# Summing the Hyena filters' absolute values: token tiles added on GpSimd, one TensorE sum per item

## The edit

GpSimd adds the larger values of an item's tiles 1 to 3 (or tile 1 alone) into the buffer of tile 0, one addition after another, each as soon as VectorE has made that tile's larger values and the addition before is done. TensorE waits for the last addition of the item and then makes one matmul with the matrix of ones in place of one per tile. In all there are 16 additions of 128 x 512 float32 on GpSimd, and 8 matmuls in place of 24. The place of `add_up` in TensorE's order, and all other instructions, stay as they were.

```diff
--- before.py
+++ after.py
@@ -2525,6 +2525,7 @@
         "taps_ready", "taps_absolute", "taps_larger", "first_tap_cleared", "rows_padded"))
     cos_full, cos_free, sin_full, sin_free, copied, made = (k.named(s) for s in (
         "cos_full", "cos_free", "sin_full", "sin_free", "odd_copied", "spectrum_made"))
+    summed = k.named("taps_summed")
     u = [k.uses.copy() for _ in range(3)]
     with ExitStack() as ctx:
         z, angle, whole, hid = (k.sb(f"f_{s}", TOK, ctx) for s in ("z", "angle", "whole", "hidden"))
@@ -2586,10 +2587,8 @@
 
             def add_up(x):
                 pe.wait_ge(k.drained[2], u[0].free(2, 2 + x))
-                for t in range(tiles[x]):
-                    pe.wait_ge(larger.sem, larger.at(tap_at[x] + t + 1))
-                    mm = pe.matmul(k.ps[2][:, :], k.c("ones"), ab[2 * t][:, :], start=t == 0, stop=t == tiles[x] - 1)
-                mm.then_inc(k.filled[2], 1)
+                pe.wait_ge(summed.sem, summed.at(tap_at[x + 1] - x - 1))
+                pe.matmul(k.ps[2][:, :], k.c("ones"), ab[0][:, :], start=True, stop=True).then_inc(k.filled[2], 1)
 
             def turn_sums(x):
                 if x == 0:
@@ -2754,10 +2753,16 @@
             for buf in (hid, w3):
                 pool.memset(buf[64:P, :], 0.0).then_inc(padded.sem, 1)
                 pool.wait_ge(padded.sem, padded.at(1 if buf is hid else 2))
+            for x in range(len(items)):
+                for t in range(1, tiles[x]):
+                    pool.wait_ge(larger.sem, larger.at(tap_at[x] + t + 1))
+                    if t > 1:
+                        pool.wait_ge(summed.sem, summed.at(tap_at[x] - x + t - 1))
+                    pool.tensor_tensor(ab[0][:, :], ab[0][:, :], ab[2 * t][:, :], ALU.add).then_inc(summed.sem, 1)
     g = tap_at[-1] // 2
     k.end(u, loaded=48, tables_loaded=80, spectrum_stored0=16 * (g // 2), spectrum_stored1=16 * (g // 2), angle_step=12,
           sine_ready=2, whole_turns=2, taps_ready=2 * tap_at[-1], taps_absolute=2 * tap_at[-1], taps_larger=tap_at[-1], first_tap_cleared=len(items),
-          rows_padded=2, cos_full=g, cos_free=g, sin_full=g, sin_free=g, odd_copied=2 * g, spectrum_made=g)
+          rows_padded=2, taps_summed=tap_at[-1] - len(items), cos_full=g, cos_free=g, sin_full=g, sin_free=g, odd_copied=2 * g, spectrum_made=g)
 
 
 def long_conv(k, w, place, spectra, norms):
```

## The program it belongs to

```python
HYENA_ORDER = 2
D_B = 1024

def hyena_filter_freqs(n, w1, b1, w2, b2, w3, freq):
    ...
    hid = jnp.sin(freq[0] * (z @ w1.astype(f32) + b1.astype(f32)))
    hid = jnp.sin(freq[1] * (hid @ w2.astype(f32) + b2.astype(f32)))
    h = (hid @ w3.astype(f32)).reshape(n, 2, HYENA_ORDER, D_B)
    deltas = jnp.abs(jnp.linspace(MIN_DECAY, MAX_DECAY, D_B, dtype=f32))
    h = h * jnp.exp(-t[:, :, None, None] * deltas)
    h_circ = jnp.concatenate(
        [h[:, 0], jnp.zeros((1, HYENA_ORDER, D_B), f32), h[:0:-1, 1]], axis=0)
    h_circ = h_circ / jnp.sum(jnp.abs(h_circ), axis=0, keepdims=True)
    return jnp.fft.rfft(h_circ, axis=0)
```

## The kernel as it stood

| | before |
|---|---|
| time, median of 3 runs | 3795.97 us (3789.47 to 3796.83) |
| the profiled execution's own time | 3793.96 us |
| its span | 3792.2 us |
| TensorE matmul busy | 3305.8 us (87%) |
| VectorE busy | 1838.3 us (48%) |
| ScalarE busy | 1211.8 us (32%) |
| GpSimd busy | 57.7 us (2%) |
| mean granted clock of TensorE | 0.945 of full speed |
| between 1431 and 1557 us of the span (126 us within the filter stage) | TensorE 119.66 us busy, VectorE 80.94, ScalarE 37.42, GpSimd 0 |

### Profiler output for the unedited kernel

One profiled execution on the slowest core, in us unless ns is written; L12 is line 12 of the kernel. 1 busy time (PEld: TensorE's weight loads), 2 busy tenths in 40 slices (PEclk: granted clock), 3 DMA queues, 4 the chain that ended last, 5 costly groups with the idle time before them and its releaser, 6 DMA issues. The chain is left out here.

```text
span 3792.2 us, 41130 instructions
## 1 busy us (share of the span) xinstructions
PE 3305.8 (87%) x16280; PEld 2621.4 (69%) x16280; DVE 1838.3 (48%) x2771; ACT 1211.8 (32%) x2083; POOL 57.7 (2%) x69
## 2 busy tenths in 40 slices
PE   7987897887898779776978989789999988979998
PEld 5866665655687544576867856668888867858886
DVE  4546597443463845773343459542222245443333
ACT  3244323344332612463212212232121233633222
POOL 0000000000000000000000002100000000000000
PEclk9998999999999989898989999889999999989999
DMA  3221211201121212682012122111111111022221
GB/s 142 80 55 56 81 53 45 78 31 52 74 89 62 73 60 88 235 342 78 23 45 89 45 76 78 45 56 67 67 55 67 56 52 39 15 89 89 100 96 60
DMA packets 49234, 291.99 MB, mean 77 GB/s; under 512 B 7495, under 2 KB 7751, under 8 KB 17912
## 3 DMA queue, kind: packets, MB, share of 16 engines
q1 hardware_dynamic: 47032, 283.05, 20.9%
q0 software_dynamic: 2048, 6.82, 0.6%
HBM read 262.84 MB, written 14.68 MB: 73 GB/s over the span
## 5 line engine op out<-in xcount | busy, mean ns | idle before, releaser
L399 PE MATMUL bank<-high,slot_high 128*128 128x512 f32 (+1 forms) x3344 | 1230.0, 368 | 146.8 <-DVE low L328 103.0
L400 PE MATMUL bank<-low,slot_high 128*128 128x512 f32 (+1 forms) x3344 | 1219.1, 365 | 0.0
L401 PE MATMUL bank<-high,slot_low 128*128 128x512 f32 (+1 forms) x3344 | 1211.7, 362 | 0.0
L379 DVE TENSOR_TENSOR slot_low<-slot,slot_high 128x2048 fp32r<-128x2048 f32 (+1 forms) x172 | 389.7, 2266 | 1200.8 <-ACT slot_high L373 1199.8
L399 PEld LDWEIGHTS bank<-high,slot_high 128*128 128x128 f32 x3344 | 635.9, 190 | 272.1 <-issue 145.6
L373 ACT ACTIVATE slot_high<-slot 128x2048 fp32r<-128x2048 f32 (+1 forms) x172 | 325.7, 1893 | 1380.0 <-PE bank L401 1120.2
L401 PEld LDWEIGHTS bank<-high,slot_low 128*128 128x128 f32 x3344 | 633.9, 190 | 102.9
L400 PEld LDWEIGHTS bank<-low,slot_high 128*128 128x128 f32 x3344 | 636.1, 190 | 98.1 <-issue 4.6
L803 DVE TENSOR_REDUCE peak<-bank 128x1 f32<-128x128 f32 (+2 forms) x224 | 109.3, 507 | 176.1 <-PE bank L923 70.0
L853 ACT ACTIVATE prob<-bank,peak_bias 128x128 f32<-128x128 f32 (+2 forms) x224 | 119.6, 539 | 108.9 <-DVE peak_bias L811 108.8
L436 PE MATMUL bank<-slot_high,high 128*128 128x256 f32 x448 | 127.9, 286 | 27.3 <-DVE low L326 27.3
(11 more groups left out here) (366 smaller groups left out, 4053.4 us busy)
## 6 DMA issues: line engine op xcount, KB each, us to landing
mod_raw<-in_mod SPq DMA_DIRECT2D x48, 1024.0 KB, 6.7
slot<-in_gu SPq DMA_DIRECT2D x44, 1024.0 KB, 4.8
slot<-in_a_in SPq DMA_DIRECT2D x32, 1024.0 KB, 4.8
slot<-in_e_rest SPq DMA_DIRECT2D x16, 1024.0 KB, 4.8
slot<-in_down SPq DMA_DIRECT2D x16, 1024.0 KB, 4.7
spectra<-f_spectrum SPq DMA_DIRECT2D x12, 1024.0 KB, 3.8
h_spectrum<-spectra SPq DMA_DIRECT2D x12, 1024.0 KB, 4.9
slot<-in_a_out SPq DMA_DIRECT2D x8, 1024.0 KB, 5.3
```

The costliest lines, as they stand in the source:

```text
L379: dve.tensor_tensor(k.slot_low[s][:, 0:n], k.slot[s][:, 0:n], k.slot_high[s][:, 0:n].bitcast(F32), ALU.subtract).then_inc(k.low[s], 1)
L399: pe.matmul(out, wh, xh, start=kt == 0, stop=False)
L400: pe.matmul(out, wh, xl, start=False, stop=False)
L401: mm = pe.matmul(out, wl, xh, start=False, stop=kt == self.kt - 1)
```

## Expected

TensorE was taken as nearly always busy, waiting only for VectorE. Items 0 to 2 lose 1.8 us, item 3 gains 2.6, short items lose 0.8 and gain 1.7: -1.7 us, against 1.7 to 3.4 of clock; 3795.5 us, range 3786 to 3802.

## Measured

New time over old: 1.0025, so close to no change.

The changed kernel takes 3805.71 us (median of 9 runs, 3801.69 to 3808.82) against 3795.97 us before: ratio 1.0025, 95% interval 1.0016 to 1.0034. It is slower, by about 9.5 us, with 6 to 13 us inside the interval; no change was forecast.

What follows compares the result with a forecast made beforehand.

Steps and rivals of the forecast that it cites:

- Item 3: Last long item: VectorE's slack before its fold was to take up the hold-up, so 2.6 us of TensorE's saving stay.
- The hold-up: Items 0 to 2: each GpSimd addition delays VectorE's two-SBUF-input operations about 1 us, three delay the pairs about 3.2 us.
- That GpSimd would be done in time for the sum: End of each item: GpSimd finishing too late for the sum was counted as nothing, since a whole transform lies between.
- The clock: TensorE behind longer waits: a lower clock may give back 1.7 to 3.4 us, in one more slow stretch or two.
- The gain of TensorE: Ones-sums: about 2.6 us less per long item, about 0.85 us per short item, 13.7 us in all.
- two of the short items: Items 4 and 5: VectorE's 0.59 us idle ahead of the taps is less than the hold-up; about 0.4 us lost each.
- The two others: Short items 6 and 7: forecast to gain 0.85 us each.
- the -1.7 forecast: All eight items, before any clock loss: 1.8 - 2.6 + 0.8 - 1.7 = -1.7 us.
- The strongest way to the other side: VectorE's two-SBUF-input tensor_tensor takes no turns with GpSimd: nearly all 13.7 us saved, 3783 us; faster was given 0.2.

## Review

### Why the prediction was wrong

**The main cause.** Each of GpSimd's additions blocks VectorE for 1.07 us where VectorE has operations with two SBUF inputs, 3.2 us per long item (512 tokens in four tiles; items 0 to 3 are long), and this happens on the path for which TensorE waits ahead of the second half of an item's transform. In items 0 to 2 TensorE then stands still for 4.4 to 5.6 us, its clock falls to a mean of about 0.59 of full speed, and the next eight matmul records take 6.1 to 6.3 us in place of 3.7 to 5.4. This costs 9.7 us of waiting and 5.7 us of clock; the shorter sums give back 7.7 us, less 0.8 us in new waits for taps: 8.5 us lost. Item 3, where VectorE had idle time ahead of its fold, gains 2.3 us, the four short items together nothing. The stage went from 168.0 to 174.4 us. With the same additions begun behind VectorE's first fold (the operation that releases the transform's bank) the stage took 154.0 us and the kernel 3782.7, a ratio of 0.9964 to the kernel before: it is the place of the additions in time that makes the loss, not the additions. With the additions left where they are and unused matmuls put into the three waits, the clock stayed up and the kernel took 3797.1 us in place of 3805.7.

**The hold-up: right.** The prediction read from the long convolution that two such operations and GpSimd take turns, about 1 us each, and put 3.2 us on each of items 0 to 2. The time from the first half of the transform to the second grew by 3.21 to 3.23 us in each. An operation of the tap pairs, 0.68 us when alone, took up to 1.76 us in its turn; with the additions moved behind the first fold, the folds, with one operand in PSUM, stayed at 0.68 us beside an addition, and the addition at 1.27. The Trainium skill, page "SBUF — State Buffer", section "Who interferes with whom", says that a VectorE instruction with two SBUF inputs contends with a GpSimd instruction that reads SBUF, and that one with at most one SBUF input, outside the two-port modes, doesn't. The traces agree on both. That GpSimd would be done in time for the sum was right too: in item 0 its additions ended 15 us ahead of it.

**The clock: the term that was mis-sized, and the step that failed.** The prediction had one row of 5.40 us behind a wait of 2.34 us (item 0) and one of 3.70 us behind 1.17 us (item 1). Its own hold-up made the waits of items 0 to 2 about 4.4 to 5.5 us, each longer than the one that had already gone with a fall. By its rows, falls in items 1 and 2 as well were the likely case, at least the 3.4 us that it named as the most; yet it called them a possibility, and its 3795.5 us has room for about 1.2 us. Nor did it count that a longer wait may cost item 0 more than it already lost. Measured: 0.9, 2.5 and 2.4 us, 5.7 in all. With matmuls that nothing reads in those waits, the additions unchanged, the clock stayed at full speed, the stage was 7.9 us shorter (the slow stretch that the kernel before had in item 0 went as well) and the kernel equal to the one before (1.0001, 0.9991 to 1.0010), at 3797.1 us within the range that was forecast. With one matmul per item and no additions, the kernel was faster (0.9973) and the clock held in items 1 and 2: fewer matmuls don't lower the clock here, standing still does.

**Item 3: near the forecast, on a slack that a slow stretch had made.** The prediction said that VectorE's slack ahead of the fold in this item swallows the hold-up, so that 2.6 us stay; 2.3 us were measured. The slack was there because the kernel before ran this item's first half slowly, in 5.40 us. The changed kernel ran it in 3.70, as the four others did, but TensorE then waits 1.23 us for the fold: from the first half to the second 8.4 us passed in place of 8.7. An estimate from these rows: had the first half run at full clock before, the hold-up would have cost 1.4 us here too.

**The gain of TensorE: a little too large.** The prediction counted 2.6 us for each long item. The sum is 2.6 us shorter, but the taps that follow now meet VectorE still at the last fold: TensorE waits 0.46 us in the middle of them, and in items 0 and 1 only 2.2 us remain. The long sum had hidden that fold. In two of the short items VectorE sets the pace; they lose 0.75 us each, where 0.4 was forecast, and TensorE waits 1.64 us for the taps. The two others gain 0.9 and 0.7 us, where 0.85 each was forecast.

**The sum.** Without the clock in items 0 to 2 the stage would have changed by 6.4 - 5.7 = +0.7 us, against the -1.7 forecast; the gap is mainly the new waits in the taps, the two short items and 0.3 us each in item 3 and ahead of item 0. The clock makes it clear of no change. The strongest way to the other side that the prediction named, no turns between GpSimd and VectorE and 3783 us, didn't come; the way that did, slow matmuls behind all three long waits, was left to part of a term.

**What stays open.** The runs give +9.5 us, interval 6 to 13. The stage shows 6.4 of it in one pair of profiles, and 7.3 counted to the first matmul behind it. The other 2 us are not located; they are within the interval, and smaller than the 9 us by which parts of the program with the same instructions differ between profiles. Why the clock fell behind some waits of 1.1 to 2.8 us and not behind others of the same length, no run shows.

### What to carry to other kernels

Before work goes to GpSimd, read what VectorE does in those microseconds: beside operations with two SBUF inputs each of GpSimd's additions (1.26 us when alone) cost VectorE 1.07 us, and beside operations that read one operand from PSUM they cost it nothing, so one wait that moves the work there can turn a loss into a gain (here 3805.7 us became 3782.7; about 3 us of that is a slow stretch in item 7 that no run ties to the move). When TensorE is made to wait longer in a stage where it was nearly always busy, count the matmuls behind the wait at the lower clock as the likely case, if a row of the same trace shows it behind a shorter wait. Shortening TensorE's work uncovers what it hid: look at what the next matmuls wait for.

### What the runs showed of the hardware

- What a fall of the clock costs behind a wait: eight matmul records of 512 columns (four float32 matmuls) took 3.70 us at full clock, 5.32 to 6.77 us behind 4.38 us of standing still, and 3.70 us again when 3.60 us of unused matmuls filled most of the same wait.
- Behind all six waits of 4.4 to 5.6 us ahead of a transform's second half (in the changed kernel, and with GpSimd's additions added and all matmuls kept) the clock fell. Behind shorter ones it went either way: behind 2.75 us ahead of item 7 the granted clock was 0.50 in the kernel before and 1.00 with the later additions; behind 1.11 us and eight one-column matmuls ahead of item 3, the next eight records took 5.40 us (0.67) in the kernel before and 3.70 us (1.00) with GpSimd's additions added and all matmuls kept.
- GpSimd's addition of 128 x 512 took 1.26 us with VectorE idle, 1.27 beside VectorE operations that read PSUM and about 1.65 in turn with VectorE's two-input operations; one of those, 0.68 us alone, took up to 1.76 us.
- An estimate that takes the slow rows of one profile as fixed misses by several us: with one matmul per item and no additions the stage beat its estimate by 3.5 us, with the later additions by 5.
